# The softmax weights of the expert rows: from eight ScalarE copies to eight VectorE multiplies

## What was changed

The eight pieces of gsmR for each pair are written by VectorE, as products of the exponentials and the reciprocal, right after the reciprocal at the topc of the first head, and no longer by ScalarE at the topa of the second. The semaphore between the two engines goes, and rsum has one buffer. The plan's costs follow: 3.3 instead of 3.0 for VectorE in each ranking event, 2.4 less for ScalarE at topa, other costs for the last event; and rows of a pair may be placed one event earlier.

```diff
@@ ranking @@
                                   z=4 * BASE[k] + m, y=self.at["rank", k, m],
-                                  act=.8 * (hd == 0 and part == "c") + 2.4 * (hd == 1 and part == "a"), dve=3.0)
-                    if part == "a" and hd == 1 and m:
+                                  act=.8 * (hd == 0 and part == "c"), dve=3.3)
+                    if part == "c" and hd == 0 and m:
                         before, ib = divmod(m - 1, n)
                         ev.ready = (BASE[k] + ib, before)
                     yield
-        ev = self.add("gsm", g=k, z=4 * BASE[k] + pairs - 1, act=3.2, dve=.2)
+        ev = self.add("gsm", g=k, z=4 * BASE[k] + pairs - 1, act=.8, dve=2.0)
@@ ScalarE @@
             def exps(z):
 
                 b = z % 2
-                st.settle()
                 eng.wait_ge(s["top_done"], 2 * z + 2)
@@
-            def weights(z, p, pair):
-
-                eng.wait_ge(s["sum_inv"], z + 1)
-                if p >= KEEP:
-                    eng.wait_ge(s["w_done"], (p - KEEP + 1) * ROWS)
-                for hd in range(2):
-                    for g2 in range(2):
-                        for i in range(2):
-                            there, h = slice(g2 * HALF, (g2 + 1) * HALF), 2 * pair + hd
-                            done = A_(gsmR[i * HALF:(i + 1) * HALF, p % KEEP, g2, h * 8:h * 8 + 8],
-                                      es[there, z % 2, hd, :].rearrange("p (q i) -> p i q", i=2)[:, i, :],
-                                      ACT.Copy, scale=rsum[there, z % 2, hd:hd + 1])
-                            if hd + g2 + i < 3:
-                                st.step(done)
-                done.then_inc(s["gsm_done"], 1)
@@
-                elif k == "topa" and ev.j == 1 and ev.i:
-                    pair, i = divmod(ev.i - 1, len(GROUPS[ev.g]))
-                    weights(ev.z - 1, BASE[ev.g] + i, pair)
                 elif k == "gsm":
                     exps(ev.z)
-                    weights(ev.z, BASE[ev.g + 1] - 1, 3)
@@ VectorE @@
-            def softmax(z):
-
+            def softmax(z, p, pair):
+                b = z % 2
                 dve.wait_ge(s["exp_done"], z + 1)
-                if z >= 2:
-                    dve.wait_ge(s["gsm_done"], z - 1)
-                v.reciprocal(rsum[:, z % 2, :], esum[:, z % 2, :]).then_inc(s["sum_inv"], 1)
+                st.link(v.reciprocal(rsum[:, :], esum[:, b, :]))
+                for hd in range(2):
+                    for g2 in range(2):
+                        for i in range(2):
+                            there, h = slice(g2 * HALF, (g2 + 1) * HALF), 2 * pair + hd
+                            done = v.tensor_scalar(
+                                gsmR[i * HALF:(i + 1) * HALF, p % KEEP, g2, h * 8:h * 8 + 8],
+                                es[there, b, hd, :].rearrange("p (q i) -> p i q", i=2)[:, i, :],
+                                rsum[there, hd:hd + 1], None, ALU.mult)
+                done.then_inc(s["gsm_done"], 1)
```

More of the change, by code:

```diff
@@ L683, in build @@
         esum = sb("esum", [P, 2, 2])
-        rsum = sb("rsum", [P, 2, 2])
+        rsum = sb("rsum", [P, 2])
         ps = ctx.enter_context(nc.psum_tensor("ps", [P, 8, 512], F32))
@@ L701, in build @@
             sm_done state_done zero_done zv_done sq_done ms_done std_done x_done tmp_free gate_done in_free
-            h2_done gm_in hl_in cond_done top_done exp_done sum_inv gsm_done idx_done dot_done w_done row_free sum_done
+            h2_done gm_in hl_in cond_done top_done exp_done gsm_done idx_done dot_done w_done row_free sum_done
             acc0_free acc1_free gt2_in yx_in y_sum y_sq y_ms y_std y_done y_out
@@ L1830, in _ @@
                     if ev.j == 0 and ev.i:
-                        softmax(ev.z - 1)
+                        pair, i = divmod(ev.i - 1, len(GROUPS[ev.g]))
+                        softmax(ev.z - 1, BASE[ev.g] + i, pair)
                 elif k == "gsm":
-                    softmax(ev.z)
+                    softmax(ev.z, BASE[ev.g + 1] - 1, 3)
 def units_of(w):
```

## The program it belongs to

```python
def block(xt):
    qp = (xt @ wq).reshape(t, PEER_HEADS, 2, PEER_DKEY // 2)
    sc = jnp.einsum('thsk,hsnk->thsn', qp, subkeys).astype(jnp.float32)
    top_s, top_i = lax.top_k(sc, PEER_TOPK)
    cand_s = (top_s[:, :, 0, :, None] + top_s[:, :, 1, None, :]).reshape(t, PEER_HEADS, PEER_TOPK * PEER_TOPK)
    cand_i = (top_i[:, :, 0, :, None] * PEER_NKEYS + top_i[:, :, 1, None, :]).reshape(t, PEER_HEADS, PEER_TOPK * PEER_TOPK)
    best_s, best_p = lax.top_k(cand_s, PEER_TOPK)
    expert = jnp.take_along_axis(cand_i, best_p, axis=-1)
    g = jax.nn.softmax(best_s, axis=-1)
    act = jax.nn.gelu(jnp.einsum('thkd,td->thk', u_tab[expert], xt).astype(jnp.float32))
    wgt = (g * act).astype(xt.dtype)
    return jnp.einsum('thk,thkd->td', wgt, v_tab[expert]).astype(xt.dtype)
```

## Baseline

| | |
|---|---|
| time, median of 3 runs | 4811.71 us (4803.96 to 4814.55) |
| the profiled execution | 4814.55 us, span 4812.8 us |
| TensorE busy | 3817.9 us, 79% of the span |
| VectorE busy | 2838.7 us, 59% |
| ScalarE busy | 1639.3 us, 34% |
| GpSimd busy | 1613.8 us, 34% |
| HBM read and written | 1684 MB, 350 GB/s over the span |

### One profiled run, no edit

One profiled execution on the slowest core, in us unless ns is written; L12 is line 12 of the kernel. 1 busy time (PEld: TensorE's weight loads), 2 busy tenths in 40 slices (PEclk: granted clock), 3 DMA queues, 4 the chain that ended last, 5 costly groups with the idle time before them and its releaser, 6 DMA issues. The chain is left out here.

```text
span 4812.8 us, 44036 instructions
## 1 busy us (share of the span) xinstructions
PE 3817.9 (79%) x11761; PEld 1565.0 (33%) x11761; DVE 2838.7 (59%) x6525; ACT 1639.3 (34%) x5130; POOL 1613.8 (34%) x1312
## 2 busy tenths in 40 slices
PE   6899799989998767999866678889777656666666
PEld 4645355554444312344322123334222211111110
DVE  1112587665576696454489875554568995544444
ACT  4110245332122343333334443333434443333333
POOL 0000023222222133344333333444333325555554
PEclk8999899999999867999977679999987766666666
DMA  7554688889999897999989989999999879999998
GB/s 258 212 188 182 224 314 314 317 300 364 360 397 374 319 356 285 384 391 387 401 337 376 407 332 406 406 394 394 414 402 387 338 276 396 408 422 414 414 421 352
DMA packets 290057, 1687.28 MB, mean 351 GB/s; under 512 B 29136, under 2 KB 71184, under 8 KB 111120
## 3 DMA queue, kind: packets, MB, share of 16 engines
q0 software_dynamic: 184320, 1342.26, 70.3%
q1 hardware_dynamic: 97472, 318.79, 17.5%
q10 hardware_dynamic: 8016, 23.42, 1.5%
HBM read 1646.57 MB, written 37.78 MB: 350 GB/s over the span
## 5 line engine op out<-in xcount | busy, mean ns | idle before, releaser
L959 POOL DMA_INDIRECT slots<-in_peer,idxR x1280 | 1607.5, 1256 | 3143.2 <-PE ps L1255 2004.3
L1255 PE MATMUL ps<-slots,lhs 128*64 128x512 f32 x4544 | 1509.9, 780 | 775.1 <-ACT lhs L1010 748.4
L1524 DVE CUSTOM_DVE_ANT_0 slots<-slots,h2R 128x1024 f32<-128x1024 f32 x1280 | 1543.3, 1224 | 689.4 <-issue 632.5
L1239 PE MATMUL ps<-ring,arena 128*128 128x512 f32 (+1 forms) x3996 | 1579.1, 552 | 58.0 <-DMA ring<-in_wq 28.4
L1239 PEld LDWEIGHTS ps<-ring,arena 128*128 128x128 f32 x3996 | 765.8, 195 | 890.1 <-issue 804.5
L1255 PEld LDWEIGHTS ps<-slots,lhs 128*64 128x64 f32 x4544 | 298.9, 160 | 1880.2 <-ACT lhs L1010 1593.8
L999 ACT ACTIVATE gelus<-dots 128x1 f32<-128x1 f32 x1280 | 256.5, 200 | 1480.3 <-DVE dots L1524 1473.8
L1010 ACT ACTIVATE lhs<-fold,wgts 128x64 f32<-128x64 f32 x1136 | 396.0, 349 | 37.0
L1002 ACT ACTIVATE wgts<-gelus,gsmR 128x1 f32<-128x1 f32 x1280 | 377.9, 295 | 42.4 <-ACT gelus L999 0.2
L1239 PE MATMUL ps<-ring,slots 128*128 128x512 f32 (+1 forms) x704 | 250.8, 518 | 0.0
L1536 DVE SCALAR_TENSOR_TENSOR slots<-slots,wgts 128x1024 f32<-128x1024 f32 x135 | 173.1, 1283 | 97.1 <-ACT wgts L1002 90.1
(11 more groups left out here) (197 smaller groups left out, 2376.1 us busy)
## 6 DMA issues: line engine op xcount, KB each, us to landing
ring<-in_whead SPq DMA_DIRECT2D x24, 2048.0 KB
ring<-in_wa SPq DMA_DIRECT2D x24, 2048.0 KB
ring<-in_wq SPq DMA_DIRECT2D x16, 2048.0 KB
slots<-in_peer,idxR POOLq DMA_INDIRECT x1280
ring<-in_wlate SPq DMA_DIRECT2D x16, 1024.0 KB
ring<-in_wgc SPq DMA_DIRECT2D x16, 1024.0 KB
ring<-in_wgb SPq DMA_DIRECT2D x8, 2048.0 KB
ring<-in_wout SPq DMA_DIRECT2D x8, 2048.0 KB
```

The costliest lines, as they stand in the source:

```text
L959: g.indirect_dma_start(out=slot(R), out_offset=None, in_=a["peer"], in_offset=bass.IndirectOffsetOnAxis(ap=idxR[:, p % KEEP, g2, col:col + ...
L1239: done = mm(out, lhsT, rhs, start=n == 0, stop=n == len(pairs) - 1)
L1255: done = mm(ps[j * HALF:(j + 1) * HALF, g2, :], weights, slot(R)[:, D + j * UW:D + (j + 1) * UW], start=start, stop=stop)
L1524: v.tensor_tensor_reduce(out=u, in0=u, in1=h2R[:, g2, :], scale=1.0, scalar=0.0, op0=ALU.mult, op1=ALU.add, accum_out=dots[:, R % LHS:R % ...
```

## Forecast, written ahead of the run

VectorE was taken to bound the ranking stretches, transfers the stretch before and the tail. VectorE's work +34, plan -15 and ScalarE -3 summed to +16 us, about 4826, taken as 4820 us; range 4788 to 4845.

## Timing with the edit

The kernel now needs 1.1% more time.

The changed kernel takes 4861.77 us (median of 4 runs, 4857.04 to 4867.78) against 4807.84 us: ratio 1.0113, 95% interval 1.0092 to 1.0135, so 54 us slower (44 to 65).

A forecast was written before the change was run, and what follows sets the result against it.

The forecast's parts named there:

- VectorE sets the pace in the ranking: In the ranking stretches VectorE is busiest, 47.5 and 46.9 of 50 us, so its added time mostly adds to the kernel.
- VectorE's new work: In the later groups' ranking, 32 pairs at 1.35 us cost 43 us, of which +34 us remain after gaps absorb some.
- The price of one multiply: Each 64x8 multiply on VectorE takes 162 ns, so the eight cost 1.3 us a pair.
- The share that VectorE's gaps would absorb: In the later ranking, VectorE's waits for gathered rows take in about a fifth of its new work.
- the first group's 8 pairs: In the first group, the 8 pairs rank beside long matmuls, so their multiplies cost nothing.
- The plan, forecast -15 us from 18 rows: In the last three groups, ranking takes in 18 rows from transfer-bound stretches, saving 23 us at most, 15 counted.
- ScalarE's loss of 95 us, forecast -3 us: ScalarE loses 320 copies of 298 ns; under half busy in the ranking, it returns only 3 us.

## Afterwards

### Why the prediction was wrong

The forecast was 4820 us, in a range of 4788 to 4845; the time is 4861.77 us, slower by 54. The terms of the forecast add up to +16 us (on the 4811.71 us of before that is 4828, not the 4826 written), and 4820 is 8 us above before. That VectorE sets the pace in the ranking and that the kernel gets slower was right; the size of VectorE's term was not.

**The main cause.** In the ranking of the last three groups VectorE sets the pace, and the eight multiplies of each pair go whole into the time. With the multiplies moved from ScalarE to VectorE and the placement of the rows left as it was, the kernel was 56 us slower (ratio 1.0116), so the move alone makes the loss. With the multiplies added on VectorE while ScalarE kept its copies, the kernel was 74 us slower (ratio 1.0154); its three later ranking stretches, each from the first to the last one-hot comparison of its group, were 55.8 us longer (1092.2 against 1036.4) with 51.7 us more of VectorE (1000.4 against 948.6). When the 32 pairs of those groups stayed on ScalarE and only the first group's 8 were moved, the kernel was at 1.0005 of before.

**VectorE's new work, forecast +34 us: this step failed, and it carries nearly all of the error.** It measured +74 us (66 to 82; 70 by the medians). Two parts of it were mis-sized.

- The price of one multiply. It was taken from the index operation of the same 64x8 shape, 162 ns. That operation has a constant as its scalar; the multiply reads its scalar per partition, and took 230 ns. Written with a broadcast tensor operand instead, it took 161 ns, and the three later ranking stretches came down by 15.7 us, from 1115.8 to 1100.1, with 15.5 us less of VectorE; the whole kernel was faster by 11 us by the ratios and 18 us by the medians. The trace of before held a warning:

```profile
L1745 DVE TENSOR_TENSOR arena<-arena 128x1024 f32<-128x1024 f32 x10 | 12.3, 1226 | 0.3
L1536 DVE SCALAR_TENSOR_TENSOR slots<-slots,wgts 128x1024 f32<-128x1024 f32 x135 | 173.1, 1283 | 97.1 <-ACT wgts L1002 90.1 <-DVE arena L1699 2.9 <-DVE tmp L1685 2.2
L1533 DVE TENSOR_SCALAR slots<-slots,wgts 128x1024 f32<-128x1024 f32 x9 | 6.8, 751 | 5.1 <-ACT wgts L1002 4.8 <-DVE arena L1699 0.2
L1743 DVE TENSOR_SCALAR arena<-arena,mv,rsts 128x1024 f32<-128x1024 f32 x10 | 8.1, 810 | 0.0
L1567 DVE TENSOR_SCALAR nmax<-bv 128x1 f32<-128x1 f32 x80 | 12.3, 154 | 2.7
```

  The operation on two tensors takes 57 ns more when it also reads a scalar per partition (1226 to 1283), and the tensor-scalar operation takes 59 ns more with two such scalars than with one (751 to 810); with a constant it takes 154 ns on a tile of 128x1, so it isn't the operation itself that is slow. The price has to come from a row with the same operation and the same kinds of operands, not only the same shape.
- The share that VectorE's gaps would absorb, forecast a fifth. None was: its idle time in the three stretches was 87.8 us before and 91.8 us with the multiplies added. The forecast leaned on 64.7 us in which VectorE waited before its dot products. The profile names no releaser for them ("issue"), so that they were waits for gathered rows isn't shown, and they came from a window of 3400 to 3980 us, of which the part up to 3569 is dense layers: 56.2 of the 64.7 us lie there. In the ranking stretch alone (waits of the kernel before, 3569 to 3969 us: total, times, longest) it is:

```profile
DVE slots L1524 <- issue: 8.5, 9, 2.3
DVE slots L1524 <- DMA slots<-in_peer,idxR: 7.6, 2, 6.5
```

So 8.5 us of 400 in place of 64.7, and 7.6 us that are waits for gathered rows. The window has to be cut to the stretch in which the change acts before a wait is counted as slack.

With 230 ns and nothing absorbed, the same sum gives 32 x (8 x 0.230 + 0.05) = 60 us, where 55.8 us were measured in the later ranking stretches. The other 14 to 18 us lie outside them. The forecast had the first group's 8 pairs free. In the profile with the multiplies on both engines that ranking is 11.1 us longer than before and the stretch behind it 6.9 us shorter (by 3 to 16 us it is shorter in every other profile too, so that part belongs to the profile of before); with only that group moved the whole kernel was +2 us (-3 to +8), ScalarE's relief for those pairs included. How the 14 to 18 us divide stays open.

**The price of small operations.** The multiply with the scalar broadcast took 161 ns; with the scalar read per partition it took 69 ns more (230). "VectorE: DVE Perf Modes" of the Trainium skill, in its section on the TRN2 errata, gives (N + 151)/0.96 ns for an f32 tensor_tensor add, found exact at 512 and 2048 elements, and advises "Mitigate by tiling ≥512 elements". For 8 elements that formula makes an estimate of 166 ns, near the 161 ns here. "ScalarE: Activation LUTs" of the Trainium skill states, in its section "What ACT_TABLE_LOAD costs", that each per-partition operand adds about 93 ns to a ScalarE instruction. This trace agrees: 200 ns for the gelu of 128x1, without such an operand, and 295 ns for the scaled copy of the same shape, though the two differ in their function too.

**The plan, forecast -15 us from 18 rows.** The new costs alone made the kernel 9 us faster (ratio 0.9981, 3 to 15 us), with 14 rows more in the later ranking stretches and 2 more in the first; the sign was right and the size at the edge of the interval. A row in a ranking stretch cost 1.7 us (24.1/14), not 1.3. Under the move the plan gave no gain that can be seen: 1.0113 with the new plan, 1.0116 with the old.

**ScalarE's loss of 95 us, forecast -3 us.** In the ranking stretches it returned nothing: their length was 1092.2 us with the copies and 1091.7 us without. Over the whole kernel the term was too small. Leaving out 83 us of copies gave back 9 us (ratio 0.9982, 3 to 14 us), in a kernel that also leaves most softmax weights at zero; and with the multiplies on VectorE, the kernel that keeps the copies was 14 us (medians) to 18 us (ratios) slower than the one without. Where that lies, single profiles don't settle.

**The sum.** 74 - 9 - 9 = +56 us, against +54 us measured, where the terms are the multiplies, ScalarE's relief and the plan, each measured alone on the kernel before. That they meet within 2 us is in part luck: their intervals are 11 to 16 us wide, and taken one after another the steps are +74 for the multiplies, -18 for the relief and -1 for the plan. Firm are the total and the multiplies' cost in the later ranking stretches.

### What to carry to other kernels

Before work is moved from an idle engine to another, cut the window to the stretch where it runs: an engine at 59% of the span was busy for 90% or more of the ranking stretches, and there each microsecond of its new work cost about one. Price a small instruction by a row with the same operation and the same kinds of operands, since at 8 elements the form in which the scalar is given made 230 ns of 161. A relief of the engine that doesn't bound the stretch (55 us of ScalarE here) returned nothing there.

### What the runs showed of the hardware

A VectorE multiply of 64x8 f32 with a scalar per partition took 230 ns, the same product with the scalar broadcast as a tensor operand 161 ns, 69 ns less for each of 320 instructions. Eight of them in a row took 1.92 us, 0.24 us each, with no overlap:

```profile
3732.77 0.17 DVE L1577 RECIPROCAL rsum<-esum 128x2 f32<-128x2 f32 x1
3732.97 1.92 DVE L1582 TENSOR_SCALAR gsmR<-es,rsum 64x8 f32<-64x8 f32 x8
```

(Timeline of the changed kernel: start us, us; the reciprocal and its linked wait add 0.2 us, of which the reciprocal itself was there before.)
